# Expert down weights loaded as row pairs, and the rows between the products turned in four quarters

### What is the reference?

```python
def swiglu(x, w_g, w_u, w_d):
    return (jax.nn.silu(x @ w_g) * (x @ w_u)) @ w_d

def body(y, inp):
    e, toks, wr = inp
    out = swiglu(x[toks], w_gate[e], w_up[e], w_down[e]) * wr[:, None]
    return y.at[toks].add(out), None
```

### What does the change do?

The down weight is loaded as two neighbouring rows a partition, one piece of 8 KB, where a partition held rows p and p + 128, two pieces of 4 KB. The inner dimension of the turned block must then lie by parity: even columns of `hm` first, odd columns next. The one transpose becomes four f32 products with a 64x64 part of the identity, for each half of the partitions and each parity; the wait before them becomes an instruction of its own.

```diff
@@ expert_w, load_expert
-                    wd.rearrange("(k p) n -> p k n", p=P)]
+                    wd.rearrange("(p k) n -> p (k n)", k=2)]
...
             for t, src in enumerate(expert_w(l, e)):
-                dst = ring[:, s, t, :]
-                if t == 2:
-                    dst = dst.rearrange("p (k n) -> p k n", k=2)
-                sp.dma_start(dst, src).then_inc(sem, 16)
+                sp.dma_start(ring[:, s, t, :], src).then_inc(sem, 16)
@@ pe_body
-            pe.wait_ge(M(l, "hm"), n + 1)
-            pe.transpose(PS[:, 5, 256:384], hm[b], K["ident"]).then_inc(M(l, "th"), 1)
+            wait_alone(pe, M(l, "hm"), n + 1)
+            for odd in range(2):
+                for half in range(2):
+                    r = slice(64 * half, 64 * half + 64)
+                    m = pe.matmul(PS[r, 5, 256 + CAP * odd:256 + CAP * odd + CAP], hm[b][r, odd::2], K["ident"][r, r],
+                                  start=(odd == 0), stop=True, skip_group_check=True)
+            m.then_inc(M(l, "th"), 1)
```

### Where does the old version spend its time?

How to read it: one execution, slowest core, us unless ns; L and a number is a source line. 1 busy time by engine, 2 the same in 40 slices (tenths; PEclk the granted TensorE clock), 3 DMA queues, 4 the chain that set the end, 5 groups by cost and what they waited for, 6 DMA issues and landing times.

```text
span 1612.9 us, 28438 instructions
## 1 busy us (share of the span) xinstructions
PE 1540.8 (96%) x10814; PEld 936.0 (58%) x10814; DVE 569.6 (35%) x1709; ACT 438.6 (27%) x975; POOL 145.7 (9%) x208
## 2 busy tenths in 40 slices
PE   5999999999999999999898989989999999999997
PEld 2668675555555555555477667755555555555554
DVE  4124555632221221222236973466222222212223
ACT  1211121232223222222233144212322222223223
POOL 0001301000000000000020052011000000000000
PEclk9999999999999999999989989999999999999999
DMA  9796668999999999999693745479999999999992
GB/s 368 313 357 204 248 258 339 387 401 416 417 416 416 417 416 416 417 417 417 238 327 97 192 159 180 139 280 388 409 417 416 417 416 417 416 417 416 416 416 105
DMA packets 132290, 553.13 MB, mean 343 GB/s; under 512 B 19503, under 2 KB 36861, under 8 KB 93830
## 3 DMA queue, kind: packets, MB, share of 16 engines
q1 hardware_dynamic: 113746, 514.28, 80.6%
q0 software_dynamic: 15472, 35.02, 6.1%
q10 hardware_dynamic: 3012, 3.00, 0.6%
HBM read 563.19 MB, written 8.96 MB: 355 GB/s over the span
## 4 chain that ended last, share of the span: by engine, by line
PE 80%; DMA 9%; DVE 6%; ACT 2%; issue 1%; ACTq 1%; SPq 0%; DVEq 0%
PE PS L1489 25%; PE PS L1513 13%; DMA ring<-in_moe_w_down 9%; PE PS L1448 8%; PE PS L790 5%; PE PS L950 4%; PE PS L1440 3%; PE PS L1455 2%; PE PS L2050 2%; PE PS L2046 2%; PE PS L1501 2%; PE PS L477 2%; DVE arena L1718 1%; ACT arena L1800 1%; PE PS L2102 1%
## 5 line engine op out<-in xcount | busy, mean ns | idle before, releaser
L1489 PE MATMUL PS<-ring,arena 128*64 128x256 f32 x4288 | 491.6, 382 | 8.2 <-DMA ring<-in_moe_w_down 5.7
L1489 PEld LDWEIGHTS PS<-ring,arena 128*64 128x64 f32 x4288 | 310.0, 137 | 186.5 <-issue 50.8
L1513 PE MATMUL PS<-ring,arena 128*64 128x512 f32 x1072 | 260.3, 606 | 1.4 <-ACT arena L1802 1.4
L1718 DVE TENSOR_TENSOR arena<-arena,PS 128x128 f32<-128x128 f32 x134 | 38.5, 287 | 495.3 <-ACT arena L1800 495.3
L1810 ACT COPY arena<-PS 64x512 f32<-64x512 f32 x134 | 77.5, 578 | 296.0 <-PE PS L1513 282.9
L1448 PE MATMUL PS<-rows,onehot 128*128 128x512 f32 x520 | 154.4, 418 | 0.0
L1706 DVE TENSOR_SCALAR rows<-arena 128x512 fp32r<-128x512 f32 x130 | 62.8, 483 | 247.8 <-ACT arena L1811 247.8
L1513 PEld LDWEIGHTS PS<-ring,arena 128*64 128x64 f32 x1072 | 65.2, 136 | 130.6 <-issue 100.8
L1800 ACT ACTIVATE arena<-PS 128x128 f32<-128x128 f32 x134 | 37.2, 278 | 330.0 <-PE PS L1489 330.0
L1440 PEld LDWEIGHTS PS<-cst,arena 128*128 128x128 f32 x552 | 71.8, 194 | 80.2 <-issue 78.3
L1830 POOL COPY arena<-arena 128x1 int32 (+1 forms) x71 | 14.9, 210 | 1088.6 <-PE PS L1440 904.1
(11 more groups left out here) (542 smaller groups left out, 1383.4 us busy)
## 6 DMA issues: line engine op xcount, KB each, us to landing
ring<-in_moe_w_gate SPq DMA_DIRECT2D x134, 1024.0 KB, 13.4
ring<-in_moe_w_up SPq DMA_DIRECT2D x134, 1024.0 KB, 15.8
ring<-in_moe_w_down SPq DMA_DIRECT2D x134, 1024.0 KB, 18.9
ring<-in_w_ada SPq DMA_DIRECT2D x36, 1024.0 KB, 12.1
ring<-in_gla_w_in SPq DMA_DIRECT2D x8, 1152.0 KB, 13.9
ring<-in_w_ada SPq DMA_DIRECT2D x8, 1152.0 KB, 12.1
ring<-in_dsa_w_in SPq DMA_DIRECT2D x6, 1024.0 KB, 20.9
arena<-in_state_gla POOLq DMA_DIRECT2D x8, 512.0 KB, 7.1
```

Of the source, the lines that this page charges most:

```text
L1489: m = pe.matmul(PS[64 * half:64 * half + 64, 5, 0:256].rearrange("p (g n) -> p g n", g=2), rows[:, k, CAP * b:CAP * b + CAP], gu[:, :, k, ...
L1513: m = pe.matmul(PS[64 * j:64 * j + 64, 7, :], hTt[b][:, kk * CAP:(kk + 1) * CAP], ring[:, s, 2, kk * D + 512 * j:kk * D + 512 * j + 512], ...
```

### How long did it take before?

| what | value |
|---|---|
| median of 3 runs | 1611.17 us (1600.59 to 1613.44) |
| profiled execution | 1614.78 us, span 1612.9 us |
| TensorE busy (PE) | 1540.8 us, 96% of the span |
| weight loads of TensorE (PEld) | 936.0 us, 58% |
| VectorE, ScalarE busy | 569.6 us, 438.6 us |
| granted clock of TensorE, mean | 0.985 |
| DMA | 553.13 MB in 132290 packets, mean 343 GB/s; 416 to 417 GB/s in the slices of the expert loops |
| landing of gate, up, down, median after issue | 13.4, 15.8, 18.9 us |

### What was predicted before the run?

The prediction took TensorE, not the loads, to bound the expert loop: 134 x 0.2 = 27 us of turn less 5 us of load waits is 22 us, so 1611 becomes about 1633 us, 8 in 10 within 1608 to 1656.

### Did it help?

The kernel now needs 1.8% more time.

The changed kernel takes 1637.9 us (1633.6 to 1640.0) against 1607.8 us (1600.6 to 1613.4) for the kernel before: a ratio of 1.0185, 95% interval 1.0167 to 1.0204. That is 30 us more, where 22 us more was forecast.

The account below looks back on a forecast made before the run.

Parts of the forecast that it names:

- That TensorE sets the pace, not the loads: Expert loop: 4288 gate/up passes leave TensorE idle only 8.2 us in all, though DMA engines are busy in nearly every slice.
- That the turn is not hidden: Even expert: added rows move back; odd expert: the down product, waiting for ScalarE's copy, moves by 0.2 us.
- The size of the turn: Turning the 128x128 block on TensorE: 0.2 us more an expert, 27 us over 134 experts.
- The slot of eight passes: Turn on TensorE: eight passes at an estimated 45 ns, 0.36 us in place of about 0.15 us.
- 30 ns a pass: Cheaper case for the turn's small passes on TensorE: the kernel would take about 1615 us; no separate chance given.
- That the load is off the path, but for its waits: Down weight load: larger pieces give back at most TensorE's 5.7 us of waits for it; 5 counted.
- The step that 5 us for the load are to be taken from the turn's cost: Sum over the expert loop: 27 us of turn less 5 us of load waits is 22 us more.
- The strongest way to the other side: Turn: eight passes pairwise under each other's start-up cost no more than the transpose; 5.7 us go: 1605 us; no separate chance.

Follow-up runs that it names:

- run 7: Not a run's label: "a run 7 us above the median" means the profiled run of the kernel before, nothing changed, 1614.8 us.

### Why the prediction held in direction and fell short in size

The main cause of the measured 30 us is the turn on TensorE. One transpose of 128x128, recorded as one pass, became four f32 products, recorded as eight passes with eight weight loads, on the engine that sets the pace. Experts are worked in pairs, an even and an odd one, and a steady pair takes 15.88 us instead of 15.30: 0.29 us an expert. With the new turn alone, and the old load, the kernel took 1638.9 us, as slow as with the whole change (1637.9 us; 1607.8 before). With the new load alone, a steady pair took 15.30 us, as before.

- That TensorE sets the pace, not the loads: right for the changed kernel, and before the change only for the first two thirds of each loop. In the last third the loads had used up their lead and were the slower side: seven pairs of the first layer took 15.77 us each instead of 15.30, with the DMA moving 415 to 417 GB/s, as in the steady part.
- That the turn is not hidden: right. The odd expert's down product started 0.18 us later after the start of the turn (0.93 instead of 0.75 us), and in the even one the added rows moved back by 0.20 us. In the loop of the first layer the changed kernel took 20.0 us longer than the kernel with the new load alone, 0.30 us an interval.
- The size of the turn, forecast as 0.2 us more an expert, was the mis-sized term: it measured 0.29 to 0.30 us, some 39 us over 134 experts instead of 27. The slot of eight passes was well sized in sum (0.36 us forecast, 0.39 measured), and that is luck: with the products written twice, eight more passes took the engine 0.24 us longer, 30 ns each instead of the 45 estimated, and 0.15 us were paid once. For 30 ns a pass, the price that came true, the prediction named about 1615 us (its own 0.15 us for the old turn would give 1618). The prediction left out what comes ahead of the slot. With one transpose, but its wait an instruction of its own, a pair took 0.14 us longer (9 us in all): the even expert's turn starts 0.09 us later and holds the engine 0.05 us longer. In odd experts the first small product starts 0.10 us later, and its weights are no longer loaded under the matmuls before it.
- That the load is off the path, but for its waits: right in kind, and too small. The prediction took the 5.7 us of waits listed on the page as the most that the load could give back, and counted 5. Pair by pair, late weights cost the profiled run 10.6 us: a part of the idle time (0.35 us ahead of one expert, for example) is listed as issue, and behind the longest wait, 2.73 us, 32 passes took 5.36 us instead of 3.67 while the granted clock was down to 0.50. With the new load alone the loops were 10 us shorter than in that run (7.0 and 3.1); against the median, and less an extra pair of expert passes that changed values had brought in, the whole run was 6 us shorter.
- The step that 5 us for the load are to be taken from the turn's cost held, but not because of the load. With the turn alone the waits vanished as well, and the loads landed after 6.9 to 11.3 us with 4 KB pieces as they did with 8 KB (6.7 to 11.0). A slower TensorE asks for the weights later: in the runs with 8 KB pieces the median landing of the down weight was 17.4 us at 15.30 us a pair, 15.9 at 15.44, 14.0 at 15.64, 11.0 at 15.88 and 10.7 at 16.35. The relief comes with the slowdown, and beside the new turn the new load is worth about 1 us (1638.9 to 1637.9), within the spread of the runs. So the median's 30 us are about 39 us of turn less some 9 us; this 9 is a difference of two sums. Late weights account for it in kind (10.6 us in a run 7 us above the median), but the two profiled runs also differ by 5 us outside the loops, so its exact share stays open.
- The strongest way to the other side, small passes hidden under each other's start-up, did not come: each pass added 30 ns even when eight more followed.

Not measured: the four products with the wait attached as before. That the wait costs its 9 us beside the four products too, and the products the other 30 of the 39 us, is thus argued from the run with one transpose.

### What carries over to other kernels?

Where TensorE is busy nearly without a gap, a better load can return only what late weights cost, and any matmul work traded for it is paid in full, per expert. Read that cost from the starts of successive turns (10.6 us here), not from the listed waits alone (5.7 us). Count passes, not products: an f32 product was two passes here and a transpose one, so four quarters of a transpose were eight passes. Then look ahead of the slot as well: here 0.09 to 0.10 us an expert came from the turn's later start. A landing time that halves after a change is no gain by itself; look whether the loop has merely become slower.

### What did the runs show that was not expected?

- An f32 operand streamed with a stride of 8 bytes slowed its passes: 32 of them took 3.85 us instead of 3.67 us, 5%.
- Changing values in the first layer changed the work of the second: 136 expert passes instead of 134, at 18.8 us for the overflow pair. Without the count this would have read as a loss of 12 us by the load (1622.0 against 1609.3 us).
- In its steady slices the load with 8 KB pieces alone moved 419 to 421 GB/s, where 4 KB pieces for the down weight stood at 416 to 417.
